# Unread products at the ends of the stages of layers 2 and 3, and a key compression issued one by one among the products of the next tile

## The edit

A helper `unread` issues n bfloat16 products of 512 columns from a constant tile into a PSUM bank that nobody reads any more. It is called at the end of `even_in` (7), `even_attention` (6), `odd_in` (5) and `sparse_attention` (5), at the start of `out_swiglu` in both layers (6 each), at its end in layer 2 (6), and at the start of `odd_in` (16). The 32 compression matmuls of the odd layer are issued one behind each of matmuls 9 to 40 of the 48 of tile 4, no longer all between tiles 3 and 4.

```diff
+def unread(pe, into, low, n):
+
+    stream(pe, into.rearrange("p (a n) -> p a n", n=P), low[:, 0, :], low[:, 1, :].unsqueeze(1).broadcast_to([P, 4, P]), n)
...
-    def multiply(self, pe, k):
+    def multiply(self, pe, k, between=None):
...
                     ins = self.nc.tensor.matmul(self.pY[:, slot, t, 0:n], x[:, c, t * P:(t + 1) * P], w[:, slot, c, 0:n],
                                                 start=(term == 0 and c == 0), stop=(term == 2 and c == KC - 1),
                                                 skip_group_check=True)
+                    done += 1
+                    if between and done > KC:
+                        between(done - KC - 1)
         ins.then_inc(self.product, 1)
...
@@ out_swiglu @@
                 pe.sem_inc(down_done, 2)
+                unread(T, pG[:, 0, :], low, 6)
...
                 last_down(n_blocks - 1, (n_blocks - 1) % 2)
+                if not last:
+                    unread(T, pG[:, 0, :], low, 6)
...
@@ even_in @@
                 ins.then_inc(kb_turned, 1)
+                pe.wait_ge(pr.moved, n_tiles - 1)
+                unread(nc.tensor, pr.pY[:, 0, 0, :], low, 7)
...
@@ even_attention @@
                 add_values(units - 1)
+                pe.wait_ge(probs_left, units)
+                pe.wait_ge(probs_right, units - 4)
+                unread(nc.tensor, pT[:, 0, :], low, 6)
...
@@ odd_in @@
+                def compress(n):
+                    if n < CMP_LEN:
+                        a, m = divmod(n, CMP_LEN // 2)
+                        last = 2 * m + CMP_STRIDE * (n_cols - 1) + 1
+                        ins = nc.tensor.matmul(sc[:, a, 0:n_cols], w1s[:, a, m, :], xp[:, a, 2 * m:last:CMP_STRIDE], start=(m == 0),
+                                               stop=(m == CMP_LEN // 2 - 1))
+                        if n == CMP_LEN - 1:
+                            ins.then_inc(hidden, 1)
+
+                unread(nc.tensor, pr.pY[:, 1, 0, :], low, 16)
                 pr.begin_pe(pe)
                 for k in range(n_tiles):
-                    pr.multiply(pe, k)
+                    if k == 4:
+                        pe.wait_ge(x_lower, 1)
+                        pe.wait_ge(x_upper, 1)
+                        pr.multiply(pe, k, compress)
+                    else:
+                        pr.multiply(pe, k)
...
-                    if k == 3:
-                        pe.wait_ge(x_lower, 1)
-                        pe.wait_ge(x_upper, 1)
-                        for a in range(2):
-                            for m in range(CMP_LEN // 2):
...
-                        ins.then_inc(hidden, 1)
...
                 turn_twice(1, 2).then_inc(kw_turned, 1)
+                pe.wait_ge(pr.moved, n_tiles - 1)
+                unread(nc.tensor, pr.pY[:, 0, 0, :], low, 5)
...
@@ sparse_attention @@
                 add_values(units - 1)
+                unread(nc.tensor, pT[:, 0, :], low, 5)
```

More of the change, by code:

```diff
@@ L343, in begin_pe @@
                     ins.then_inc(self.turned, 1)
-    def multiply(self, pe, k):
-        n, slot = self.tiles[k][1], k % 2
+    def multiply(self, pe, k, between=None):
+        n, slot, done = self.tiles[k][1], k % 2, 0
         pe.wait_ge(self.hi_ready, k + 1)
@@ L415, in pair_of, with out_swiglu @@
     return wt[:, n].rearrange("p c n -> p (c n)")[:, 0:2 * D].rearrange("p (c n) -> p c n", c=2)
-def out_swiglu(nc, held, name, con, oT, out, wt, first_in, gain, n_blocks, w_gate, w_up, w_down, x, xn, start=(), last=None):
+def out_swiglu(nc, held, name, con, oT, out, wt, first_in, gain, n_blocks, w_gate, w_up, w_down, x, xn, low, start=(), last=None):
     NJ = D_EXPERT // P
@@ L3279, in __init__, with odd_in @@
         self.gates = sb("gates", [P, TT, 3 * C_H])
-def odd_in(nc, held, out, con, x, norm, w_in, y, first, o, pe_emb, w1, w2):
+def odd_in(nc, held, out, con, x, norm, w_in, y, first, o, low, pe_emb, w1, w2):
     n_tiles = len(ODD_TILES)
@@ L3797, in out_ffn @@
             out_swiglu(nc, held, name, con, oT, out_weights, wt, arrived_of[out_name], a["norm_ffn_2"][layer], D_FF // D_EXPERT,
-                       up_of(a["ffn_w_gate_2"], layer), up_of(a["ffn_w_up_2"], layer), down(a["ffn_w_down_2"]), x, mix, start=start, last=last)
+                       up_of(a["ffn_w_gate_2"], layer), up_of(a["ffn_w_up_2"], layer), down(a["ffn_w_down_2"]), x, mix, low, start=start, last=last)
         with Held(nc) as held, ExitStack() as even:
@@ L3817, in hybrid_kernel @@
                 o = OddTiles(inner, nc)
-                odd_in(nc, held, out_weights, con, x, a["norm_mix_2"][1], w["od_w_in_2"], y, first["in3"], o, w["od_cmp_pe_2"], w["od_cmp_w1_2"],
+                odd_in(nc, held, out_weights, con, x, a["norm_mix_2"][1], w["od_w_in_2"], y, first["in3"], o, low, w["od_cmp_pe_2"], w["od_cmp_w1_2"],
                        w["od_cmp_w2_2"])
```

## The program it belongs to

```python
def compress(x, pe, w1, w2):
    B, T, G, d = x.shape
    chunks = x.reshape(B, T // CMP_STRIDE, CMP_STRIDE, G, d)
    blocks = jnp.concatenate([chunks[:, :-1], chunks[:, 1:]], axis=2) + pe[None, None, :, None, :]
    flat = blocks.transpose(0, 1, 3, 2, 4).reshape(B, -1, G, CMP_LEN * d)
    return jnp.einsum('bngf,fe->bnge', jax.nn.gelu(flat @ w1), w2)

def swiglu(h, w_gate, w_up, w_down):
    return (jax.nn.silu(h @ w_gate) * (h @ w_up)) @ w_down

# second_block, the loop over layers 2 and 3
        h = rmsnorm(x, norm_mix[layer])
        ...
            y = h @ od_w_in[j]
            qc, kc_raw, vc_raw, ks, vs, kw, vw, gc = split_cols(y, ODD_SPLITS)
            o_c = nsa_mixer(qc, kc_raw, vc_raw, ks, vs, kw, vw, gc, od_cmp_pe[j], od_cmp_w1[j], od_cmp_w2[j], pos)
            mix = o_c @ od_w_out[j]
        x = x + mix
        x = x + swiglu(rmsnorm(x, norm_ffn[layer]), ffn_w_gate[layer], ffn_w_up[layer], ffn_w_down[layer])
```

## Baseline

| | |
|---|---|
| time, median of 3 runs | 1129.85 us (1123.79 to 1134.23) |
| the profiled execution's own time, and its span | 1124.25 us, 1122.1 us |
| TensorE matmul busy | 985.7 us (88% of the span) |
| VectorE busy | 596.0 us (53%) |
| ScalarE busy | 470.7 us (42%) |
| GpSimd busy | 104.6 us (9%) |
| mean granted TensorE clock, of full speed | 0.952 |

### Profiler output for the unedited kernel

How to read it: one execution, slowest core, us unless ns; L and a number is a source line. 1 busy time by engine, 2 the same in 40 slices (tenths; PEclk the granted TensorE clock), 3 DMA queues, 4 the chain that set the end, 5 groups by cost and what they waited for, 6 DMA issues and landing times. The chain is left out here.

```text
span 1122.1 us, 20430 instructions
## 1 busy us (share of the span) xinstructions
PE 985.7 (88%) x8661; PEld 708.9 (63%) x8661; DVE 596.0 (53%) x958; ACT 470.7 (42%) x795; POOL 104.6 (9%) x111
## 2 busy tenths in 40 slices
PE   6998899789666677997889999997998889999996
PEld 5675787445333343885548777774886547777773
DVE  5667588431000004798764554536886864645543
ACT  6456552310000004663555455424665655534532
POOL 3410360000000001025000000002040000000000
PEclk9999898889888999998899999998998999999998
DMA  8723005999999996662062755634842033666520
GB/s 279 242 89 128 2 3 201 423 397 420 421 421 421 421 414 226 230 224 94 21 225 77 249 183 179 211 112 133 265 139 76 1 118 128 225 224 222 187 77 38
DMA packets 108453, 228.58 MB, mean 204 GB/s; under 512 B 7273, under 2 KB 86171, under 8 KB 93787
## 3 DMA queue, kind: packets, MB, share of 16 engines
q1 hardware_dynamic: 105403, 219.38, 53.9%
q0 software_dynamic: 2976, 8.14, 2.5%
HBM read 224.63 MB, written 1.05 MB: 201 GB/s over the span
## 5 line engine op out<-in xcount | busy, mean ns | idle before, releaser
L584 DVE SCALAR_TENSOR_TENSOR ffn_wu_lo<-ffn_w_up,ffn_wu_hi 128x2048 f16<-128x2048 f32 x40 | 90.0, 2288 | 32.6 <-ACT ffn_wu_hi L500 32.4
L1180 PE MATMUL rw_pB<-ring,kept 128*32 128x256 f32 x864 | 71.9, 430 | 27.5 <-DMA ring<-in_w_up 21.3
L723 PE MATMUL ffn_pG<-ffn_hT_hi,ffn_wu_lo 128*128 128x256 f16 x320 | 87.2, 273 | 0.0
L723 PE MATMUL ffn_pG<-ffn_hT_hi,ffn_wu_hi 128*128 128x256 f16 x320 | 87.2, 273 | 0.0
L723 PE MATMUL ffn_pG<-ffn_hT_lo,ffn_wu_hi 128*128 128x256 f16 x320 | 87.2, 273 | 0.0
L723 PE MATMUL ffn_pU<-ffn_hT_hi,ffn_wu_hi 128*128 128x256 f16 x320 | 87.2, 273 | 0.0
L723 PE MATMUL ffn_pU<-ffn_hT_lo,ffn_wu_hi 128*128 128x256 f16 x320 | 87.2, 273 | 0.0
L723 PE MATMUL ffn_pU<-ffn_hT_hi,ffn_wu_lo 128*128 128x256 f16 x320 | 87.2, 273 | 0.0
L500 ACT ACTIVATE ffn_wu_hi<-ffn_w_up 128x2048 f16<-128x2048 f32 x40 | 74.2, 1900 | 13.5 <-DMA ffn_w_up<-in_ffn_w_up 9.0
L601 DVE SCALAR_TENSOR_TENSOR ffn_hidden<-ffn_pU,ffn_gated 128x512 f32<-128x512 f32 x22 | 15.2, 690 | 111.2 <-ACT ffn_gated L518 111.2
L1180 PEld LDWEIGHTS rw_pB<-ring,kept 128*32 128x32 f32 x864 | 38.9, 124 | 54.3 <-issue 41.8
(11 more groups left out here) (660 smaller groups left out, 2183.4 us busy)
## 6 DMA issues: line engine op xcount, KB each, us to landing
ring<-in_w_gate SPq DMA_DIRECT2D x27, 1024.0 KB, 26.1
ring<-in_w_up SPq DMA_DIRECT2D x27, 1024.0 KB, 26.7
ring<-in_w_down SPq DMA_DIRECT2D x24, 1024.0 KB, 26.2
ffn_w_down<-in_ffn_w_down SPq DMA_DIRECT2D x22, 1024.0 KB, 5.0
ffn_w_up<-in_ffn_w_gate SPq DMA_DIRECT2D x20, 1024.0 KB, 7.6
ffn_w_up<-in_ffn_w_up SPq DMA_DIRECT2D x20, 1024.0 KB, 9.9
wt<-in_ev_w_in SPq DMA_DIRECT2D x9, 1024.0 KB, 5.6
wt<-in_od_w_in SPq DMA_DIRECT2D x9, 1024.0 KB, 6.4
```

The costliest lines, as they stand in the source:

```text
L584: return nc.vector.scalar_tensor_tensor(out, whole, scale, hi, ALU.mult, ALU.subtract)
L723: ins = T.matmul(p[:, s, j * SEQ:(j + 1) * SEQ], w[:, s, m, c, j::NJ], h[:, c, :], start=(n == 0), stop=(n == 3 * KC - 1))
L1180: ins = nc.tensor.matmul(into[i * CAP:(i + 1) * CAP, 0:D_EXPERT], h[:, c, i * CAP:(i + 1) * CAP], held[:, c * D_EXPERT:(c + 1) * D_EXPERT] ...
```

## Measured

Change in run time: +0.48%.

| | before | with the change |
|---|---|---|
| time, median of 20 runs each | 1125.74 us (1120.06 to 1140.61) | 1130.6 us (1127.28 to 1134.91) |
| ratio to before | | 1.0048, 95% interval 1.0028 to 1.0068 |
| profiled execution: own time, span | 1124.25 us, 1122.1 us | 1134.91 us, 1133.1 us |
| last matmul of layer 1 ends | 438.28 us | 443.15 us |
| from there to the end of the span | 683.85 us | 689.97 us |

The kernel became half a per cent slower. The profiled execution of after is the slowest of its 20. Of the 11.0 us between the two spans, 4.9 us lie in layer 1, which the change does not touch. The rest, 6.1 us, lies in layers 2 and 3, and that is the part to explain.

A forecast was written before the change was run, and what follows sets the result against it. It took TensorE as the limit almost throughout layers 2 and 3, slowed by its clock after block seams. About 7 us back, less 2.6 us of products, compression at zero, made about 4.5 us less: 1125 us, range 1116 to 1133.

The forecast's parts named there:

- I count that as zero: Moved compression in the odd layer: some weight loading hidden, against GELU ahead of tile 4's move and later VectorE work; net zero.
- weight loading that would hide: Compression among tile 4's products, 7.5 us alone: some weight loading may hide there, an estimated 2 us.
- some 3 us of later GELU: Odd layer's compression: a cost of some 3 us from its GELU coming later, counted only in the case for slower.
- its rival: Layers 2 and 3: clock falls anyway or a little later, leaving 2.6 us of products and later GELU; about 1135 us.
- about 7 us: Clock loss taken back in all at the even projection, odd layer's start, odd attention and even attention: about 7 us.
- Even projection, 1.6 us: Even output projection's first 10 us, granted clock 0.84: unread products take back the 1.6 us lost.
- Odd layer's start, 2 us: Start of the odd layer, clock 0.66 over 10 us, TensorE busy 6.81 us: 2 of 3.4 us taken back.
- Odd attention, 2 us: Seam at the odd attention, a short one, clock 0.66 over 10 us: 2 of 3.4 us taken back.
- Even attention, 1 to 2 us: Early in the even attention, where the granted clock is 0.50: 1 to 2 us taken back.
- The six products ahead of the even projection: Start of each SwiGLU block: six unread products delay its first projection by 1.3 us, twice, 2.6 us together.
- The strongest way to the other side: Layers 2 and 3: clock falls all the same or later; 2.6 us of products, some 3 us GELU remain; about 1135 us.

## Looking back

### Why the prediction was wrong

The prediction was 1125 us, 4.5 us less than a median of 1129.85 us from three runs. The change took 1130.6 us, and the kernel before 1125.74 us over twenty runs: 4.9 us more, not 4.5 us less. That 1130.6 us lies inside the range of 1116 to 1133 us is no merit of it: the range was laid around a base 4.1 us too high.

**The main cause.** The change moved the odd layer's compression from between tiles 3 and 4 to among the products of tile 4, but left its GELU where it stood in ScalarE's program: ahead of the move of tile 4 and the rounding of tile 6. ScalarE could begin on the compression's result 5.0 us ahead of the end of tile 4's product before, and 0.7 us ahead of it after, so the GELU with its 1.28 us table load, and a 1.05 us rounding of output weights behind it, now held both up by about 2 us. VectorE's low part of tile 6 began 4.6 us and not 2.6 us behind tile 5's start, and TensorE's transposes behind tile 7 waited 3.5 us and not 0.6 us. The clock then fell (a mean of 0.57 over 4 us), and from tile 7 to tile 8 it took 11.7 us in place of 7.8 us: 3.9 of the 6.1 us that layers 2 and 3 lost in the profiles, and the largest of the gains and losses that add up to them. With the compression moved and nothing else, the wait was again 3.5 us (1127.6 us, 0.3% above before, though the interval includes no change). With the GELU's place in ScalarE's order as the only further change, the wait was 0.6 us both with the unread products (1125.4 us) and without them (1122.1 us). So the wait is shown to be this cause's. For the time there are two pairs of kernels that differ in the GELU's place alone: 1.0048 against 1.0015 of the kernel before with the unread products, and 1.0031 against 0.9984 without them. Their mean is 0.40%, with an interval of about 0.1% to 0.7% worked out from the four recorded ones: an estimated 4.5 us, and not zero. That it is the whole of the 4.9 us is not shown.

The Trainium skill ("TensorE: Matmul & The Clock Gate", section "Architectural detail: the array is 16× 32×32, not 1× 128×128") says that ScalarE's queue is strictly first in, first out. The trace agrees: tile 4's product ended at about 822.7 us, and its move stood behind the GELU until 824.90 us.

**The step that failed first** was "I count that as zero". The prediction had seen that the GELU would stand between tile 4's product and its move and that VectorE's dense work would start later. It set this off against weight loading that would hide, an estimated 2 us. The loading did not hide: a product and a compression matmul in turn take 0.33 us, and took 0.11 and 0.23 us apart; tiles 3 and 4 with the compression took 18.7 us and not 18.9 us where nothing else was changed. The lateness was not zero, because VectorE was already what the transposes waited for before (0.6 us): each further microsecond reached TensorE, and the wait grew by 2.9 us. The prediction had that price, "some 3 us of later GELU", but only in its rival and not in its sum.

**The second step that failed** was to take back "about 7 us" of clock from four places. With the unread products and the compression left between tiles 3 and 4, the kernel took 1126.1 us against 1124.62 us (ratio 1.0016, 0.9984 to 1.0047): no gain that the runs show.
- Even projection, 1.6 us: the clock fell there in the profile of before, but in neither of the two profiled executions that had no unread products and the compression moved. Those took 25.3 and 25.4 us from the attention's end to the first gate product, before 26.6 us, and with all the products 26.2 us every time. So one execution of three had the loss, and the products cost more than they gave in two of three comparisons.
- Odd layer's start, 2 us: tile 0 came 0.8 us sooner, but tile 3 then waited for its weights. The transposes ahead of it waited 1.7 to 2.3 us in all five profiles with the sixteen products, and at most 0.8 us in the three without. From the end of layer 2 to tile 3 it took 31.4 to 32.7 us with them and 30.0 to 30.7 us without. The gain turned into a wait for a transfer that was issued 0.4 to 0.8 us sooner behind layer 2's end and took 9.1 to 9.5 us in place of 7.2 to 7.9 us. The six products at the SwiGLU's end are not the reason, since without them it stayed. What slows the transfer is open.
- Odd attention, 2 us: it took 65.6 us before and 63.0 us with the change, but also 63.0 and 62.9 us in the runs without any unread product, and 64.5 to 65.6 us in the other four runs with them. The gain is not the products'. It was 62.9 to 64.8 us in all five profiles with the compression moved and 65.4 to 65.6 us in the three without; whether the move or the place where the clock fell made it so was not tried.
- Even attention, 1 to 2 us: it took 38.3 us before and in five of the seven others, 39.8 us with the change, 40.3 us with the compression alone moved. The clock fell there with the products and without.

The Trainium skill ("TensorE: Matmul & The Clock Gate", section "What's actually happening") says that the monitor behind the clock runs free of the kernel, so that the place of a change of clock varies from run to run. The traces agree: with no products ahead of it, the even projection kept the full clock in two executions, and in another the clock fell to 1.2 GHz about 1 us behind its start.

**What held.** The six products ahead of the even projection delay its start by 1.3 us, as reckoned; leaving them and those of layer 3 out gave about 1 us and not 2.6 us, since TensorE then waited longer for ScalarE behind the projection (1.5 us and not 0.3 us in layer 3). The strongest way to the other side, products at the starts and a later GELU without gain from the clock, is the one that came. It was 5.6 us more than a base of 1129.85 us, about 1135 us; on 1125.74 us it would be 1131.3 us, and 1130.6 us was measured. Its later GELU was well priced (some 3 us, measured 2.9 us of wait); that the whole comes so near is in part chance, since its products cost less than its 2.6 us and the odd layer's start and attention, which it does not have, moved by +2.5 and -2.6 us.

### What to carry to other kernels

When work is moved to a later place on one engine, move its consumers in the other engines' programs too: an in-order engine that reaches the consumer first holds up all that stands behind it, and here one step in ScalarE's order was worth 2.9 us of TensorE's wait. A wait of 0.6 us in the profile marked a chain without slack here; charge a delay of such a chain in full (here 2.0 us at its head became 2.9 us at its end). A clock loss seen in one profiled execution is one draw: before buying it back with unread products, look whether a second profile has it at the same place, and whether the work that is won meets a transfer that does not land earlier.

### What the runs showed of the hardware

Float32 matmuls of 65 columns, whose weight loads were expected to hide in part behind float16 products of 256 columns, took the full sum, 0.33 us a pair against 0.11 and 0.23 us apart. The clock fell behind a 2.0 us wait at 802 us with the whole change (mean 0.83 from 800 to 810 us), and behind a wait of 1.9 us at the same place in a kernel with fewer of the unread products it did not fall (1.00 from 791.5 to 801.5 us). The compression's 32 matmuls took 7.3 us in the profile of before and 11.3 us in a profile with the unread products and the compression in the same place, where the granted clock was 0.79 and then 0.53 in two stretches of 10 us. VectorE's rotations of 128x256 float32 took 0.42 us alone and 0.83 us while GpSimd's rotations ran beside them. A transfer of tile 3's weights (1 MB), issued 0.8 us sooner, reached ScalarE 1.3 us later, both behind the end of layer 2.
